# Projecting the frame before its norm: the norm moved to the projection's eviction, the shift to a column, and part of the modulation dots to the tail

### What is the reference?

```python
cond = jax.nn.silu(c)
mod = cond @ ada_w[l] + ada_b[l]                       # 6 x 1024 values
sh1, sc1, g1, sh2, sc2, g2 = jnp.split(mod, 6, axis=-1)
h = modulate(rms_norm(x, norm_mix_g[l]), sh1, sc1)     # h * (1 + sc1) + sh1
proj = h @ (w_in0 if first else w_in[l - 1])
...                                                    # attention and rwkv7_time_mix of proj
x = x + g1[:, None, :] * mix
h = modulate(rms_norm(x, norm_ffn_g[l]), sh2, sc2)
x = x + g2[:, None, :] * conv_ffn(h, ...)
```

### What does the change do?

The frame is no longer normed before the projection. Each frame tile, as it lands, is multiplied by its scale column and split (HI, LO), and the first two projection tiles take it up at once; the inverse norm, which is the same for all channels of a frame, multiplies the projection's result at eviction (`normed`). The shift goes through the projection as an extra pair of columns at the end of HI and LO, so a row is three pieces of up to 342 columns; for the first three tiles, which start before the shift is known, it is a set of narrow products (`bias_mm`). The shift columns become dots on VectorE like the others. The core's own frames are normed and modulated separately (`XO`). Of the 48 dots, 32 stay in the first stage and 16 (second shift and second scale) run between the last state steps and after them, with the conditioning row spread a second time and with the order of the feed-forward loads changed.

```diff
+EARLY = 4 * KT
+ADAT = 4
+STREAM = 2
+LATE = 3
+PIECE = 342
+AHEAD_W = 4
 RUN = 3
-AHEAD = 3
...
+        ADA_ORDER = [*range(KT, 2 * KT), *range(KT), *range(2 * KT, 3 * KT), *range(5 * KT, NADA), *range(3 * KT, 5 * KT)]
...
+            def load_ada(i):
+                need(sp, "ada_used", i - ADAT + 1)
+                ring = adat if i < EARLY else late_ada
+                sp.dma_start(ring[:, i % ADAT, :], adaw[ADA_ORDER[i]]).then_inc(sem(f"ada_in{i % ADAT}"), 16)
+
...
+            for t in range(KT):
+                need(sp, "sq", t - 3)
+                sp.dma_start(X[:, t, :], xF[t]).then_inc(sem(f"x_in{t % 4}"), 16)
+                load_ada(t)
+                if t < STREAM:
+                    load_pre(t)
+                if t == 1:
                     sp.dma_start(con[:, 0:3 * P], consts[:, 0:3 * P]).then_inc(sem("sums_in"), 16)
             load_pre(2)
...
-            load_ffn(0)
-            load_ffn(1)
+            for i in range(EARLY + ADAT, EARLY + ADAT + 4):
+                load_ada(i)
+                if i % 2:
+                    load_ffn((i - EARLY - ADAT) // 2)
+            for i in range(EARLY + ADAT + 4, NADA):
+                load_ada(i)
             need(sp, "mixed_in", 2)
             need(sp, "g2_mm", 2)
-            for f in range(2, NF):
+            load_ffn(5)
+            load_ffn(6)
+            need(sp, "ada_used", NADA)
+            for f in (2, 3, 4, *range(7, NF)):
                 need(sp, "down_mm", f - RING + 1)
                 load_ffn(f)
...
+            for t in range(KT):
+                act.wait_ge(sem(f"x_in{t % 4}"), 16 * (t // 4 + 1))
+                need(act, "ssq_mm", (t - 4) // 2 + 1)
+                act.activation(sqt[:, t % 4, :], X[:, t, :], ACT.Square).then_inc(sem("sq"), 1)
+                if t < STREAM:
+                    split_hi(t)
+                act.wait_ge(sem("coef"), t + 1)
+                act.activation(HI[:, t, 0:S], X[:, t, :], ACT.Copy, scale=modA[:, t:t + 1]).then_inc(sem("h_hi"), 1)
+            split_hi(2)
...
-            def ada(n):
-
-                dve.wait_ge(sem(f"ada_in{n % 4}"), 16 * (n // 4 + 1))
-                dve.wait_ge(sem("ada_used"), n)
-                dve.scalar_tensor_tensor(out=junk[:, :], in0=adat[:, n % 4, :], scalar=1.0, in1=cond[:, :], op0=ALU.mult,
-                                         op1=ALU.mult, accum_out=mod[:, n + KT:n + KT + 1]).then_inc(sem("ada_used"), 1)
-
-
...
-            def coefficients(t):
+
+            def ada(i):
+
+                n = ADA_ORDER[i]
+                ring, row_ = (adat, cond) if i < EARLY else (late_ada, late_cond)
+                dve.wait_ge(sem("cond"), 1 if i < EARLY else 3)
+                dve.wait_ge(sem(f"ada_in{i % ADAT}"), 16 * (i // ADAT + 1))
+                need(dve, "ada_used", i)
+                dve.scalar_tensor_tensor(out=ring[:, i % ADAT, :], in0=ring[:, i % ADAT, :], scalar=1.0, in1=row_[:, :], op0=ALU.mult,
+                                         op1=ALU.mult, accum_out=mod[:, n:n + 1]).then_inc(sem("ada_used"), 1)
+
+            def coefficient(t):
 
                 dve.wait_ge(sem("ada_used"), t + 1)
                 dve.scalar_tensor_tensor(out=modA[:, t:t + 1], in0=mod[:, KT + t:KT + t + 1], scalar=sbias[:, t:t + 1],
-                                         in1=vec[:, V_GMIX + t:V_GMIX + t + 1], op0=ALU.add, op1=ALU.mult)
-                dve.wait_ge(sem("ada_mm"), t + 1)
-                dve.tensor_tensor(mod[:, t:t + 1], ps[:, 6 + t % 2, 0:1], vec[:, V_ADAB + t:V_ADAB + t + 1], ALU.add).then_inc(sem("coef"), 1)
+                                         in1=vec[:, V_GMIX + t:V_GMIX + t + 1], op0=ALU.add, op1=ALU.mult).then_inc(sem("coef"), 1)
...
+                dve.scalar_tensor_tensor(out=LO[:, t, 0:S], in0=X[:, t, :], scalar=modA[:, t:t + 1], in1=HI[:, t, 0:S].bitcast(F32),
+                                         op0=ALU.mult, op1=ALU.subtract).then_inc(sem("h_lo"), 1)
+
+            def pair_squares(t):
+
+                dve.wait_ge(sem("sq"), t + 1)
+                dve.tensor_tensor(sqt[:, t % 4 - 1, :], sqt[:, t % 4 - 1, :], sqt[:, t % 4, :], ALU.add).then_inc(sem("sq_sum"), 1)
+
+            def split_lo(n):
+                dve.wait_ge(sem("whi_made"), n + 1)
+                dve.tensor_tensor(wlo[n % 4][:, :], wraw[n % 2][:, :], whi[n % 4][:, :].bitcast(F32), ALU.subtract).then_inc(sem("wlo_made"), 1)
+
+            done()
+            ada(0)
+            coefficient(0)
+            for t in range(KT):
+                if 0 < t < KT - 1:
+                    ada(t + 1)
+                    coefficient(t + 1)
+                if t < STREAM:
+                    split_lo(t)
+                if t % 2:
+                    pair_squares(t)
+                low_part(t)
+                if t == 0:
+                    ada(1)
+                    coefficient(1)
+
+            def normed(n):
+
+                b, dst = pre_bank(n), pl if n == 0 else pkv[n - 1]
+                dve.wait_ge(sem("pre_mm"), n + 1)
+                dve.tensor_tensor(dst[:, 0:2 * PIECE].rearrange("p (a c) -> p a c", c=PIECE), ps[:, b:b + 2, 0:PIECE],
+                                  rstd[:, 0:2 * PIECE].rearrange("p (a c) -> p a c", c=PIECE), ALU.mult)
+                last = dve.tensor_tensor(dst[:, 2 * PIECE:], ps[:, b + 2, 0:S - 2 * PIECE], rstd[:, 2 * PIECE:], ALU.mult)
+                last.then_inc(sem("normed"), 1)
+
...
+            ada(KT)
+            ada(KT + 1)
+            dve.wait_ge(sem("rstd"), 1)
+            normed(0)
+            ada(KT + 2)
+            normed(1)
+            for i in range(KT + 3, 2 * KT):
+                ada(i)
+            dve.wait_ge(sem("ada_used"), 2 * KT)
+            step(dve.tensor_tensor(mod[:, 0:KT], mod[:, 0:KT], vec[:, V_ADAB:V_ADAB + KT], ALU.add))
...
+            normed(2)
+            late_biases()
+            for n in range(LATE):
+                ada(2 * KT + n)
+                mixed(n)
+            edge = FIRST + HALO - 1 - (S - KW)
+            dve.wait_ge(sem("h_made"), 1)
+            dve.tensor_scalar(XO[:, :, edge:edge + 1], XO[:, :, edge:edge + 1], vec[:, V_BLKV + S // P - 2:V_BLKV + S // P - 1],
+                              None, ALU.mult).then_inc(sem("own_h"), 1)
+
+            made = 2 * KT + LATE
...
+            late = iter(range(EARLY + 2, NADA))
             for c in range(NCH):
+                ada(next(late))
                 state(NU - 1, c)
+            ada(next(late))
+            ada(next(late))
             ln_centre(1)
+            ada(next(late))
+            ada(next(late))
             ln_out(1)
 
 
-            dve.wait_ge(sem("mod"), 1)
-            dve.wait_ge(sem("x_in0"), 32)
-            step(dve.scalar_tensor_tensor(out=modA[:, KT:2 * KT], in0=mod[:, 32:40], scalar=1.0,
-                                          in1=vec[:, V_GFFN:V_GFFN + KT], op0=ALU.add, op1=ALU.mult))
+            dve.wait_ge(sem("x_in0"), 48)
             for i in range(KT):
                 dve.wait_ge(sem("out_mm"), i // 3 + 1)
                 dve.scalar_tensor_tensor(out=x1[:, i, :], in0=ps[:, i // 3, i % 3 * TOK:(i % 3 + 1) * TOK], scalar=mod[:, 16 + i:17 + i],
                                          in1=xo[:, i, :], op0=ALU.mult, op1=ALU.add).then_inc(sem("x1_made"), 1)
+            ada(next(late))
+            ada(next(late))
+            dve.wait_ge(sem("ada_used"), NADA)
+            dve.tensor_tensor(mod[:, 3 * KT:5 * KT], mod[:, 3 * KT:5 * KT], vec[:, V_ADAB + 3 * KT:V_ADAB + 5 * KT], ALU.add).then_inc(sem("mod"), 1)
+            dve.wait_ge(sem("mod"), 2)
+            step(dve.scalar_tensor_tensor(out=modA[:, KT:2 * KT], in0=mod[:, 32:40], scalar=1.0,
+                                          in1=vec[:, V_GFFN:V_GFFN + KT], op0=ALU.add, op1=ALU.mult))
...
-            pe.wait_ge(sem("cond"), 2)
-            for k in range(KT):
-                last = mm(ps[:, k // 4, k % 4 * P:(k % 4 + 1) * P], ones, junk[:, k * P:(k + 1) * P], start=(k % 4 == 0))
-            last.then_inc(sem("cond"), 1)
-            pe.wait_ge(sem("sq_sum"), KT - 1)
-            for hf in range(2):
-                last = mm(ps[:, 4 + hf, :], ones, sqa[:, hf * HALF:(hf + 1) * HALF])
-            last.then_inc(sem("ssq_mm"), 1)
-
-
-            pe.wait_ge(sem("cond"), 1)
-            def shift_mm(t):
-                pe.wait_ge(sem(f"adas_in{t % 4}"), 16 * (t // 4 + 1))
-                need(pe, "coef", t - 1)
-                for k in range(KT):
-                    last = mm(ps[:, 6 + t % 2, 0:1], adas[:, t % 4, k * P:(k + 1) * P], ccol[:, k:k + 1], start=(k == 0), stop=(k == KT - 1))
-                last.then_inc(sem("ada_mm"), 1)
-
-            def pre_block(n, k):
-
-                b = 2 * (n % 4)
-                wh, wl = whi[n % 3][:, k * P:(k + 1) * P], wlo[n % 3][:, k * P:(k + 1) * P]
+            def pre_block(n, k, shift):
+
+                b = pre_bank(n)
+                wh, wl = whi[n % 4][:, k * P:(k + 1) * P], wlo[n % 4][:, k * P:(k + 1) * P]
```

(123 more changed lines are left out.)

203 lines of the change are left out of this document (100 added, 103 removed).

### Where does the old version spend its time?

One profiled execution on the slowest core, in us unless ns is written; L12 is line 12 of the kernel. 1 busy time (PEld: TensorE's weight loads), 2 busy tenths in 40 slices (PEclk: granted clock), 3 DMA queues, 4 the chain that ended last, 5 costly groups with the idle time before them and its releaser, 6 DMA issues.

```text
span 634.8 us, 10763 instructions; the slowest of 8 cores (613.5 to 634.8 us)
## 1 busy us (share of the span) xinstructions
PE 584.3 (92%) x4055; PEld 508.4 (80%) x4055; DVE 440.9 (69%) x874; ACT 326.4 (51%) x603; POOL 193.6 (30%) x155
## 2 busy tenths in 40 slices
PE   0699999999857999999999999999998899999996
PEld 0588888889745878888888788888887799999995
DVE  1797877864497677978788687974642457777775
ACT  4565212122745776686768766756721653333332
POOL 0300312210146353444426152633000153443441
PEclk9959999999988899999999999999999988888888
DMA  8996699845300010000200020002023699999200
GB/s 240 336 345 193 189 274 277 258 182 198 114 0 1 10 38 31 1 10 1 68 2 1 1 69 2 1 1 99 3 68 132 195 322 341 347 344 349 92 1 33
DMA packets 16546, 82.02 MB, mean 129 GB/s; under 512 B 1648, under 2 KB 2416, under 8 KB 13680
## 3 DMA queue, kind: packets, MB, share of 16 engines
q1 hardware_dynamic: 16496, 81.34, 38.6%
HBM read 80.81 MB, written 0.52 MB: 128 GB/s over the span
## 4 chain that ended last, share of the span: by engine, by line
PE 77%; DVE 13%; issue 4%; ACT 4%; DMA 2%; SPq 0%; DVEq 0%; ACTq 0%
PE ps L1114 75%; DMA X<-xF 2%; DVE sh L842 2%; DVE Xf L901 1%; DVE Lm L889 1%; DVE Tr L892 1%; PE ps L1196 1%; DVE sqa L629 1%; DVE Km L890 1%; PE ps L1394 0%; DVE pe__109 L821 0%; ACT L561 0%; DVE sm L804 0%; DVE km L734 0%; DVE sm L810 0%
## 5 line engine op out<-in xcount | busy, mean ns | idle before, releaser
L1114 PEld LDWEIGHTS ps<-h,slot 128*128 128x128 f32 x704 | 95.9, 217 | 3.5 <-issue 1.7
L1114 PE MATMUL ps<-h,slot 128*128 128x130 f32 x704 | 96.3, 303 | 1.5 <-DVE h L996 1.5
L1108 POOL TENSOR_TENSOR dlo<-slot,dhi 128x1024 fp32r<-128x1024 f32 x22 | 52.0, 2363 | 133.1 <-ACT dhi L601 133.1
L471 ACT ACTIVATE XR<-ps 128x512 fp32r<-128x512 f32 x144 | 78.9, 598 | 12.6 <-PE ps L1114 10.4
L648 DVE SCALAR_TENSOR_TENSOR junk<-adat,cond 128x1024 f32<-128x1024 f32 x40 | 61.0, 1525 | 17.3 <-DMA adat<-adaw 15.3
L842 DVE SCALAR_TENSOR_TENSOR sh<-sh,pend,ps 64x64 f32<-64x64 f32 x128 | 35.7, 279 | 36.0 <-PE ps L1114 33.9
L1114 PE MATMUL ps<-XR,Pm 128*128 128x256 f32 (+1 forms) x320 | 55.7, 297 | 0.0
L1087 POOL TENSOR_TENSOR Tr<-Tr,con 128x256 fp32r<-128x256 f32 x32 | 23.3, 728 | 105.0 <-DVE Tr L892 105.0
L1040 POOL TENSOR_TENSOR wlo<-wraw,whi 128x1024 fp32r<-128x1024 f32 x9 | 23.5, 2611 | 101.6 <-ACT whi L348 101.6
L880 DVE TENSOR_TENSOR Pm<-ps,con 128x256 fp32r<-128x256 f32 x80 | 33.3, 422 | 22.4 <-PE ps L1114 21.1
L606 ACT ACTIVATE gu<-ps,vec 128x128 f32<-128x128 f32 x44 | 17.8, 455 | 57.5 <-PE ps L1114 57.5
(11 more groups left out here) (237 smaller groups left out, 1333.4 us busy)
## 6 DMA issues: line engine op xcount, KB each, us to landing
slot<-wffn SPq DMA_DIRECT2D x22, 1536.0 KB, 20.2
adat<-adaw SPq DMA_DIRECT2D x40, 512.0 KB, 7.7
wring<-wown SPq DMA_DIRECT2D x5, 1024.0 KB, 6.3
wraw<-wpre SPq DMA_DIRECT2D x9, 512.0 KB, 6.7
X<-xF SPq DMA_DIRECT2D x4, 1024.0 KB, 12.6
adas<-adaw SPq DMA_DIRECT2D x8, 512.0 KB, 14.3
wo<-wout SPq DMA_DIRECT2D x4, 1024.0 KB, 4.9
con<-consts SPq DMA_DIRECT2D x1, 736.0 KB, 11.2
```

Source lines behind the costliest of these rows:

```text
L471: act.activation(XR[:, 4 * g + 2 * b:4 * g + 2 * b + 2, :, :].rearrange("p a b c -> p (a b c)"), ps[:, 2 * g + b, :], ACT.Copy).then_inc(s ...
L1108: pool.tensor_tensor(dlo[:, f % 4, :], slots[f % RING][:, 2 * D:], dhi[:, f % 4, :].bitcast(F32), ALU.subtract).then_inc(sem("dlo"), 1)
L1114: return pe.matmul(dst, lhsT, rhs, start=start, stop=stop, skip_group_check=True)
```

### How fast was the old version?

| what | value |
|---|---|
| time, median of three runs | 637.18 us (636.63 to 638.07) |
| the profiled execution's own time | 636.57 us |
| span of the profiled core (the slowest of 613.5 to 634.8) | 634.8 us |
| TensorE busy | 584.3 us, 92% of the span |
| VectorE busy | 440.9 us, 69% |
| ScalarE busy | 326.4 us, 51% |
| moved by the transfers | 82.02 MB, 129 GB/s on average |
| the chain that ended last, by engine | TensorE 77%, VectorE 13%, issue 4%, ScalarE 4%, transfers 2% |

### Did it help?

Run time went up by 1.6%.

The change made the kernel slower: the ratio of its time to that of the kernel before is 1.0165 (95% interval 1.0138 to 1.0191); the profiled execution took 645.05 us. The forecast was 627 us, and faster. The ratio rests on 645.05 and 650.68 us after and three times before, and leaves out the slow executions (661.5 and 662.7 us after, with four cores at a granted clock near 0.93, and 669.5 us before).

A forecast was written before the change was run, and what follows sets the result against it. TensorE was taken to bound the kernel almost throughout, with VectorE pacing the streamed tiles. 637 us minus 14.5 us in the projection plus 5 us in the tail gave about 627 us, range 616 to 635 us.

The forecast's parts named there:

- the projection as a sum of TensorE's products: Projection: streaming to near 48 us, seven tiles, bias products and waiting for the shift, ending near 132 us.
- the two streamed tiles: Projection's start: VectorE paces them, about 3.8 us a frame tile; last low part near 45 us, end near 48 us.
- seven tiles of 10.9 us: Rest of the projection: each tile takes 72 times the 0.152 us of a 342-column product, 10.9 us.
- 5 us of narrow products: Projection, shift of the first tiles: bias products take some 5 us.
- 3 us of waiting for the shift: Projection: 3 us of waiting for the shift, added to tiles and bias products.
- 14 to 15 us gained: Projection ends near 132 us instead of near 146 us; nothing between there and the tail gives the gain back.
- one of 342 columns: Projection product after the change: 0.152 us, where a 512-column product costs 0.222 us.
- the strongest way to the other side: Projection: weight loads of 0.184 us pace narrower products, 504 costing 0.032 us more each, 16 us: 643 us; slower overall 0.11.
- The terms of the start: Projection before its later tiles: streaming ends near 48 us, then a 10.9 us tile, some 5 us bias products, 3 us waiting.
- the clock's rise: Projection's start: TensorE's clock rises while the first tiles stream, hidden in that streaming, which ends near 48 us.
- The tail: State steps and after: late loads, dots that do not fit and the second spreading of the conditioning cost 5 us.
- The dots do nearly fit under the state steps: Tail: one dot just fits a state step's 1.54 us; later pairs do not, 3.1 us against TensorE's 2.2 us.

### Why was the prediction wrong?

**The main cause.** The change made the feed-forward part start 20 us later (median of the cores 520.1 us instead of 500.1 us), in two places of about equal size, 9.5 us in the projection and 9 us in the tail. In the projection, the weight tiles from the sixth on are queued behind loads for the dots. These wait for VectorE to free their ring, VectorE waits for ScalarE, and ScalarE waits for the weights: a circle through the load queue, VectorE and ScalarE. With the weight loads moved ahead of the dots' loads alone, ScalarE's waits for weights on the slowest core fell from 41.4 to 12.5 us, and the core's own projection started at 147.5 us instead of 156.2 us. In the tail, the 16 dot tiles (8.4 MB) share the queue with the feed-forward weights: with the dots and their loads left out alone, the feed-forward part started 8.7 us earlier and no longer waited for weights inside. With both edits it started at 502.5 us, within 2.4 us of the kernel before. About 1 us of the 20 lies between the two places and was not followed up.

**The step that failed: the projection as a sum of TensorE's products.** The forecast let the two streamed tiles, which TensorE takes up while the frame lands, end at 48 us, added seven tiles of 10.9 us, 5 us of narrow products (two columns each, for the shift of the first three tiles) and 3 us of waiting for the shift, and so ended the projection near 132 us; nothing after it was to give back the 14 to 15 us gained. It took TensorE's work as unbroken because it had been unbroken before the change, and asked only what VectorE does while the first tiles stream. It did not follow the order of the loads against the dots that free their ring. On the slowest core the six tiles after the narrow products took 158.2 - 76.9 = 81.3 us, 13.5 us each, instead of 65.4 us. The products themselves were nearly as forecast: one of 342 columns took 20 us / 128 = 0.156 us (forecast 0.152 us), and the strongest way to the other side, weight loads setting a pace of 0.184 us, did not happen.

That VectorE runs in order can make one late dot dear. In the run with the weight loads moved it stood idle for 11.3 us before a dot that landed late. The mixing of the first tile with the frame before, whose input ScalarE had finished at 78.9 us, stood behind that dot and started only at 90.1 us. The Trainium skill, page "TensorE: Matmul & The Clock Gate", section "Architectural detail: the array is 16× 32×32, not 1× 128×128", calls ScalarE's and VectorE's queues strictly first in, first out; this trace agrees, with those 11.3 us. TensorE waited only 2.0 us for it there, but 12.3 us once the narrow products were gone and the next tile was done earlier.

**The terms of the start.** Before those six tiles the slowest core had already lost 10 us: the fourth tile started at 76.9 us, where the forecast's terms give 66.9 us. The streamed tiles ended at 54.7 us, not 48 us. VectorE did not pace them: the second tile's weight split stood behind a dot whose load was still under way, so TensorE went on without a break only from 24.0 us and then bounded the stretch itself, with the sums of squares as products of its own (about 6.5 us), which the forecast had left out. The forecast also held the clock's rise to be hidden in the streaming; but until 30.1 us the products came at about half the later rate (0.28 us apart instead of 0.16 us; core 3 has a granted 0.63 on record from 24 to 30 us), some 3 us by an estimate from these spacings. Then TensorE waited 0.9 us for the first eviction, which the forecast did not have either. The wait for the shift was 1.2 us (forecast 3), but the narrow products took 8.6 us (68.3 to 76.9 us; forecast 5), and the clock fell during them: granted 0.75 from 60 to 80 us. With three such products instead of 48 the clock in that stretch was 1.00 on the slowest core. That alone gained nothing, since TensorE then waited the 12.3 us for an eviction. With the core's own weights moved behind the dots as well, the own projection started at a median of 138.5 us, and at 135.0 us on a core whose clock held at 1.00. So the forecast's start near 132 us is nearly within reach of this design, but only with three things taken away that the change brought or left in place, and the kernel that showed it leaves out most of the shift of the first three tiles.

**The tail: right that it pays, wrong in what.** Forecast 5 us. The dots do nearly fit under the state steps, as forecast: with the slots' loads out of their way the stretch from the first output product to the feed-forward part took 43.2 to 43.9 us, against 41.6 us without the dots, so they cost 2 us. The mis-sized term was the loads. The feed-forward part uses a slot of 1536 KB (1.57 MB) every 105.8 us / 22 = 4.81 us, which is 327 GB/s, while the transfers brought 328 to 349 GB/s in each 20 us from 500 to 580 us on core 5 before the change; so slots that start late are hardly caught up. Asking for slots between the dots cost 7 to 12 us before the feed-forward part, the dots included, and 1.3 to 5.3 us in it; asking for the first two behind the dots gave 6.9 us back before it and took 7 to 11 us more in it.

**Why the profiled executions differ by only 8.5 us.** The feed-forward part of the slowest core went from 122.7 us, most of it at a granted 0.81, to 111.1 us near 1.00. On the cores that had 1.00 before, the loss is plain: core 5 went from 613.9 to 643.3 us. The forecast did not count on such a shift. In the profiled runs it goes along with the loads in the tail: where slots were asked for between the late dots (four runs), all eight cores ran the part at 0.97 to 1.00 on average; with the first two slots asked for behind the dots, or with the dots left out, four cores ran most of it at 0.81, and with the dots left out and the weight loads moved all eight did. Whether the waits in the tail keep the clock up was not tested, and a second execution of the changed kernel, 650.7 us long, shows 0.93 over the whole span on cores 6 and 7. So the 11.6 us that the slowest core gained there are nothing to count on.

### What carries over to other kernels?

When a load is queued behind loads that wait for a ring, it inherits the pace of whoever frees the ring: walk the queue order once, load by load, and ask which engine must have run what before each can be issued. An engine that runs in order and has slack on average can still stall the engine that sets the time, if one late operand stands ahead of an eviction. Work moved into a quiet stretch brings its bytes along; count them against the stream that follows, above all where that stream already needs nearly the full rate of the transfers.

### What did the runs show of the hardware?

The granted clock of TensorE took the value 0.81 for long stretches of nearly unbroken work: on cores 0, 1, 6 and 7 from 520 us on in the feed-forward part before the change; in the run with the weight loads moved and the tail's dots left out, on cores 6 and 7 from 100 to 180 us and on all eight in the feed-forward part. The same part takes 122 to 123 us there and 105.7 to 105.8 us at 1.00. The Trainium skill, page "TensorE: Matmul & The Clock Gate", section "Seeing it yourself", tells of a limiter at 13/16 of the clock that takes a whole die; 13/16 is 0.8125, which agrees with the 0.81, but before the change it held two pairs of cores while cores 2 to 5, on the same two dies, stayed at 1.00. What decides which cores it takes was not tested, and it makes schedules hard to compare by the slowest core alone.

Products of two columns were followed by the lower clock: on the slowest core after the change their start-to-start spacing went from 0.11 us to 0.21 us from 70.1 us on. Over 60 to 80 us the granted clock was 0.70 to 0.75 on the eight cores with the weight loads moved and all 48 of these products, and 0.91 to 1.00 with three in their place.
